# A block's short-convolution branch: first pieces on unnormed tokens, and more pieces ahead of the first projection

## The edit

- Six pieces (NRAW; block 0's c and v) run on `hT` that holds `x * g` without the norm's factor, each chunk cast as it lands: k % 4 == 1 by ScalarE, the others by VectorE. Their product c * v is then multiplied once by `row2`, the factor squared.
- The sums of squares go by pairs: VectorE adds two squared chunks, TensorE adds each pair up in PSUM with fp32 matmuls between the pieces.
- Then `hT` is written again, normed: 12 chunks by VectorE, four by GpSimd (times the row) and ScalarE (times g). Eight pieces (NRAW to NCHASE) follow it chunk by chunk; two of them join at k = 6.
- 12 pieces come next, so that 26 instead of 17 stand ahead of the first projection. Units 0, 5, 6, 9, 13, 14 and 18 lose their extra pieces.
- Slab 0 is asked for ahead of the chunks' end, slabs 1 and 2 when the chunks have landed.
- Window 0: squares go through four buffers instead of two, three of four casts are ScalarE's instead of every other; casts from k = 6 wait until the first block's b pieces are read.

```diff
-NSTART = 5
+NRAW = 6
+NCHASE = 14
+NHEAD = 24
+NVH = 12
+
+HEAD_BANK = (0, 1, 2, 3, 4, 7, 0, 1, 2, 3, 4, 7, 5, 6, 3, 4, 7, 5, 6, 0, 1, 2, 3, 7)
...
-    rest = list(SC[NSTART:])
-    pre = [[rest.pop(0) for _ in range(7)], [rest.pop(0) for _ in range(5)], [rest.pop(0)]]
+    rest = list(SC[NCHASE:])
+    pre = [[rest.pop(0) for _ in range(12)], [rest.pop(0)]]
     plan = [[[], [], []] for _ in range(NU)]
-    for i in range(24):
-        for _ in range(2 if i in (6, 14) else 1):
-            plan[i][0].append(rest.pop(0))
+    for i in range(23):
+        plan[i][0].append(rest.pop(0))
         if i < 22:
             plan[i][1].append(rest.pop(0))
-        if i in (0, 5, 9, 13, 18):
-            plan[i][1].append(rest.pop(0))
-        if i == 0:
-            plan[i][2].append(rest.pop(0))
...
# TensorE
             def first_sums():
-                pe.wait_ge(cv_done, 2)
+                pe.wait_ge(z_done, 6)
                 pe.wait_ge(wacc_done, KC - 1)
...
+            def own_sums(t, first, last):
+                for b in range(2):
+                    mm = pe.matmul(ps[:, 5 + b, :], lhsT=onesf[:, :], rhs=t[:, 512 * b:512 * b + 512], start=first, stop=last)
...
-            pe.wait_ge(macc_done, KC - 1)
             pe.wait_ge(const_done, 8)
-            for b, n in enumerate((512, 512, 4)):
-                pe.matmul(ps[:, 5 + b, 0:n], lhsT=onesf[:, :], rhs=sacc0[:, 512 * b:512 * b + n],
-                          start=True, stop=True).then_inc(result, 1)
-
             wait_slab(("in", 8))
             for k in range(KC):
-                pe.wait_ge(h_done, k + 1)
-                for n in range(NSTART):
...
+                pe.wait_ge(*part_done(raw_cast_v, raw_cast, k))
+                for n in range(NRAW):
+                    head_matmul(n, k)
+                q = k // 2 - 1
+                if k % 2 == 1 and q >= 0:
+                    pe.wait_ge(macc_done, q + 1)
+                    own_sums(sq0[2 * (q % 2)], q == 0, False).then_inc(msum_done, 1)
+            pe.wait_ge(msq_done, KC - 1)
+            own_sums(sq0[2], False, False)
...
+            own_sums(sq0[3], False, True)
...
+            for k in range(KC):
+                if k == 0:
+                    wait_slab(("in", 9))
+                if k < NVH:
+                    pe.wait_ge(h_done, k + 1)
+                else:
+                    pe.wait_ge(ph_done, k + 1 - NVH)
+                for n in range(NRAW, 12):
...
+                    head_matmul(n, k)
+                if k == 6:
+                    wait_slab(("in", 10))
+                    pe.wait_ge(mrs2_done, 2)
+                    for kk in range(k):
+                        for n in range(12, NCHASE):
+                            head_matmul(n, kk)
+                if k >= 6:
+                    for n in range(12, NCHASE):
+                        head_matmul(n, k)
...
# ScalarE
-                elif k >= 3:
-                    act.wait_ge(wacc_done, k - 2)
-                dst = wacc if k == 0 else wsq[k % 2]
+                elif k >= 5:
+                    act.wait_ge(wacc_done, k - 4)
+                elif k >= 2:
+                    act.wait_ge(ph_done, KC - NVH)
+                dst = wacc if k == 0 else wsq[k % 4]
                 act.activation(out=dst[:, :], in_=xf[b][:, :], func=AF.Square).then_inc(wsq_done, 1)
-                if k % 2 == 0:
+                if k == 6:
+                    act.wait_ge(z_done, 3)
+                if k % 4 != 1:
                     act.activation(out=xT[:, k, :], in_=xf[b][:, :], func=AF.Copy).then_inc(x_cast, 1)
...
+                if k % 4 == 1:
+                    act.activation(out=hT[:, k, :], in_=xm[k][:, :], func=AF.Copy, scale=colp(P_G1 + k)).then_inc(raw_cast, 1)
...
+            def last_norm(k):
+                act.wait_ge(pn_done, k + 1 - NVH)
+                act.activation(out=hT[:, k, :], in_=xm[k][:, :], func=AF.Copy, scale=colp(P_G1 + k)).then_inc(ph_done, 1)
+
             chunk_squares(0)
+            last_norm(12)
             chunk_squares(1)
+            last_norm(13)
             scale_weights(0)
+            last_norm(14)
+            last_norm(15)
             scale_weights(1)
...
# VectorE
+            def raw_half(k):
+                dve.wait_ge(xm_in[k], 16)
+                dve.tensor_scalar(out=hT[:, k, :], in0=xm[k][:, :], scalar1=colp(P_G1 + k), scalar2=None,
+                                  op0=ALU.mult).then_inc(raw_cast_v, 1)
...
+            dve.wait_ge(result, RESULT_NO[SC[NRAW - 1]])
+            dve.wait_ge(mrs_done, 2)
+            for k in range(NVH):
                 dve.scalar_tensor_tensor(out=hT[:, k, :], in0=xm[k][:, :], scalar=colp(P_G1 + k),
-                                         in1=own_row(0, WM), op0=ALU.mult, op1=ALU.mult).then_inc(h_done, 1)
+                                         in1=row[:, :], op0=ALU.mult, op1=ALU.mult).then_inc(h_done, 1)
...
+                    dve.tensor_tensor(out=raw_cv[:, :], in0=raw_cv[:, :], in1=row2[:, :], op=ALU.mult).then_inc(cvn_done, 1)
...
             lx_scale(0)
             halo_out(0)
+            scale_weights(2)
             for s in range(3):
                 conv_tap(0, s)
...
# GpSimd
+            load_slab(0)
             pool.wait_ge(xm_in[KC - 1], 16)
-            load_slab(0)
             load_slab(1)
+            load_slab(2)
+            pool.wait_ge(mrs_done, 2)
+            pool.wait_ge(result, RESULT_NO[SC[NRAW - 1]])
+            for k in range(NVH, KC):
+                pool.tensor_tensor(out=xm[k][:, :], in0=xm[k][:, :], in1=row[:, :], op=ALU.mult).then_inc(pn_done, 1)
+            load_slab(3)
```

More of the change, by code:

```diff
@@ L80 @@
 PRE, PLAN = piece_plan()
-PIECES = PRE[0] + PRE[1] + PRE[2] + [p for u in PLAN for s in u for p in s]
+PIECES = PRE[0] + PRE[1] + [p for u in PLAN for s in u for p in s]
 PIECE_NO = {p: n for n, p in enumerate(PIECES)}
@@ L101, in piece_bank @@
     n = PIECE_NO[p]
+    if n < NHEAD - NCHASE:
+        return HEAD_BANK[NCHASE + n]
     if n < THREE:
@@ L147, in piece @@
         return (p, last)
[L149 to L153, removed]
+    order = [piece(p) for p in SC[:NRAW]] + [(("bc0", b), ()) for b in range(3)]
+    order += [piece(p) for p in SC[NRAW:NCHASE] + PRE[0]]
+    order += [(("ws",), ()), (("lx", 0), ()), (("lx", 1), ())]
+    order += [piece(p) for p in PRE[1]]
     for i in range(NU):
@@ L265, in build_program @@
         xm = [at("xm%d" % k, [128, WM], F32, xm_off[k]) for k in range(KC)]
-        sq0 = [at("sqa%d" % i, [128, WM], F32, R_E + 3 * SLAB + 4128 * i) for i in range(2)]
-        sacc0 = at("sacc_m", [128, WM], F32, R_D + O_RS)
+        sq0_off = [R_E + 3 * SLAB, R_E + 3 * SLAB + 4128, R_D + O_RS, R_E + 2 * SLAB]
+        sq0 = [at("sqa%d" % i, [128, WM], F32, sq0_off[i]) for i in range(4)]
+        raw_c = at("raw_c", [128, WM], F32, R_Y + 12288)
+        raw_cv = at("raw_cv", [128, WM], F32, R_Y + 16416)
+        row = at("row", [128, WM], F32, R_Y + 20544)
+        row2 = at("row2", [128, WM], F32, R_Y + 24672)
         xf = [at("xf%d" % i, [128, 1024], F32, R_D + (4096 * i if i < 8 else O_XT + 4096 * (i - 8))) for i in range(10)]
-        wsq = [at("wsq%d" % i, [128, 1024], F32, R_E + 3 * SLAB + 4096 * i) for i in range(2)]
+        wsq = [at("wsq%d" % i, [128, 1024], F32, R_E + 3 * SLAB + 4096 * i) for i in range(4)]
         wacc = at("wacc", [128, 1024], F32, R_D + O_RS)
@@ L341, in build_program @@
         macc_done, h_done = sem("macc_done"), sem("h_done")
+        raw_cast, raw_cast_v, cvn_done = sem("raw_cast"), sem("raw_cast_v"), sem("cvn_done")
+        halo_acc = sem("halo_acc")
+        pn_done, ph_done = sem("pn_done"), sem("ph_done")
         wrs_done, rs_out = sem("wrs_done"), sem("rs_out")
@@ L358, in colp, with part_done, sb_pair @@
             return par[:, c0:c0 + 1]
-        def own_row(c0, c1):
-            return ps[:, 5:8, :].rearrange("p b n -> p (b n)")[:, c0:c1]
+        def part_done(on_act, on_dve, k):
+            return (on_act, k + 1 - (k + 3) // 4) if k % 4 != 1 else (on_dve, k // 4 + 1)
+        def sb_pair(c):
+            return (raw_c, raw_cv) if c == 0 else (sb_c, sb_cv)
         def ps3(b0):
@@ L430, in piece @@
                 n, bk = PIECE_NO[p], piece_bank(p)
-                if n == THREE:
+                if n < NHEAD - NCHASE:
+                    before = max(m for m in range(NCHASE + n) if HEAD_BANK[m] == bk)
+                    name, cnt = evac_count(SC[before])
+                    pe.wait_ge(evac[name], cnt)
+                elif n < NHEAD - NCHASE + 2:
+                    before = max(m for m in range(NHEAD) if HEAD_BANK[m] == bk)
+                    name, cnt = evac_count(SC[before])
+                    pe.wait_ge(evac[name], cnt)
+                elif n == THREE:
                     pe.wait_ge(lx_copied, 8)
-                elif n >= 2:
+                else:
                     name, cnt = evac_count(PIECES[n - (3 if n > THREE else 2)])
@@ L522, in gate_matmul, with halo_sums @@
                 last.then_inc(result, 1)
```

(126 more changed lines are left out.)

74 lines of the change are left out of this document (44 added, 30 removed).

## What the kernel has to compute

```python
def rmsnorm(x, g):
    y = xf * lax.rsqrt(jnp.mean(xf * xf, axis=-1, keepdims=True) + EPS)
    return y * g

h = rmsnorm(x, g_mix)                                  # (2, 4096, 2048)
p = h @ w_in                                           # split in seven parts
xc = causal_dwconv(lru_x, lru_conv_w) + lru_conv_b
y_lru = rg_lru(xc, lru_wa, lru_ba, lru_wx, lru_bx, lru_lambda)
y_lru = (jax.nn.gelu(lru_gate) * y_lru) @ lru_w_out
y_sc = (sc_b * causal_dwconv(sc_c * sc_v, sc_conv_w)) @ sc_w_out
merged = jax.nn.sigmoid(gate_lru) * y_lru + jax.nn.sigmoid(gate_sc) * y_sc
x = x + merged @ w_o
h = rmsnorm(x, g_ffn)
u = causal_dwconv(h @ ffn_w_up, ffn_conv_w)
x = x + (jax.nn.silu(u[..., :D_FF]) * u[..., D_FF:]) @ ffn_w_down
return rmsnorm(x, g_final)
```

## The kernel as it stood

| | |
|---|---|
| time, median of 3 (lowest to highest) | 1940.76 us (1940.32 to 1942.4) |
| profiled execution's own time | 1941.53 us |
| its span (core 6, the slowest; all 1930.1 to 1939.9) | 1939.9 us |
| TensorE matmul busy in the span | 1865.3 us (96%) |
| VectorE, ScalarE, GpSimd busy | 1068.8, 744.5, 109.0 us |
| DMA share, 0 to 20, 20 to 40 us | 0.87, 0.99 |
| DMA share, 40 to 100 us, by tens | 1.02, 1.01, 0.99, 1.01, 0.98, 1.02 |
| DMA share, 100 to 110, 110 to 130 us | 0.79, 0.82 |
| granted TensorE clock, mean of core 6 | 0.997 |

### Its profile

How to read it: one execution, slowest core, us unless ns; L and a number is a source line. 1 busy time by engine, 2 the same in 40 slices (tenths; PEclk the granted TensorE clock), 3 DMA queues, 4 the chain that set the end, 5 groups by cost and what they waited for, 6 DMA issues and landing times.

```text
span 1939.9 us, 30074 instructions; the slowest of 8 cores (1930.1 to 1939.9 us)
## 1 busy us (share of the span) xinstructions
PE 1865.3 (96%) x11582; PEld 1131.9 (58%) x11582; DVE 1068.8 (55%) x1183; ACT 744.5 (38%) x814; POOL 109.0 (6%) x177
## 2 busy tenths in 40 slices
PE   0899999999999999999999999999999999999997
PEld 0555455555566666666666656556565565656565
DVE  4888788888751111123564454563546546354557
ACT  5568797878860110101224313222131221313244
POOL 0000000000000000000000000000000000000025
PEclk9999999999999999999999999999999999999999
DMA  9986845136363344446384444435344342544404
GB/s 268 263 230 138 157 134 109 23 66 109 66 127 77 66 81 93 69 84 117 87 138 79 75 78 75 76 55 97 67 84 80 66 87 49 104 71 82 70 18 174
DMA packets 40173, 193.63 MB, mean 100 GB/s; under 512 B 3936, under 2 KB 16480, under 8 KB 20832
## 3 DMA queue, kind: packets, MB, share of 16 engines
q0 software_dynamic: 18432, 132.65, 39.2%
q1 hardware_dynamic: 21600, 59.05, 9.5%
HBM read 315.94 MB, written 8.39 MB: 167 GB/s over the span
## 4 chain that ended last, share of the span: by engine, by line
PE 91%; DMA 3%; DVE 2%; ACT 2%; issue 1%; SPq 1%; POOL 0%; DVEq 0%; ACTq 0%; POOLq 0%
PE ps L664 31%; PE ps L419 17%; PE ps L684 13%; PE ps L500 11%; PE ps L454 9%; PE ps L620 6%; PE ps L716 2%; PE ps L520 1%; DMA xm<-xmT 1%; DMA xT<-xpT 1%; DMA slab<-w_inp 1%; PE ps L538 1%; PE ps L634 1%; SPq L1487 1%; DVE xr L1398 0%
## 5 line engine op out<-in xcount | busy, mean ns | idle before, releaser
L664 PE MATMUL ps<-h2T,slab 128*128 128x342 bf16 x4128 | 600.6, 307 | 0.0
L664 PEld LDWEIGHTS ps<-h2T,slab 128*128 128x128 bf16 x4128 | 399.9, 97 | 200.5 <-issue 2.9
L684 PE MATMUL ps<-gated,slab 128*128 128x512 bf16 x1152 | 250.1, 379 | 0.0
L454 PE MATMUL ps<-hT,slab 128*128 128x342 bf16 (+1 forms) x1456 | 226.6, 310 | 4.7 <-ACT sb_c L802 2.1
L1385 DVE TENSOR_TENSOR xr<-ps,xr 128x1024 f32<-128x1024 f32 x144 | 172.2, 1220 | 97.5 <-PE ps L684 97.5
L419 PE MATMUL ps<-hT,slab 128*128 128x342 bf16 x1488 | 223.2, 308 | 0.0
L1353 DVE SCALAR_TENSOR_TENSOR acv<-upv,par_s,acv 128x1024 f32<-128x1024 f32 x88 | 112.8, 1281 | 194.7 <-ACT acv L994 194.6
L454 PEld LDWEIGHTS ps<-hT,slab 128*128 128x128 bf16 x1456 | 142.8, 98 | 87.1 <-issue 8.0
L684 PEld LDWEIGHTS ps<-gated,slab 128*128 128x128 bf16 x1152 | 112.8, 98 | 134.6
L419 PEld LDWEIGHTS ps<-hT,slab 128*128 128x128 bf16 x1488 | 144.8, 97 | 73.4
L1353 DVE SCALAR_TENSOR_TENSOR acg<-upg,par_s,acg 128x1024 f32<-128x1024 f32 x88 | 112.8, 1281 | 117.8 <-ACT acg L994 117.7
(11 more groups left out here) (143 smaller groups left out, 1821.0 us busy)
## 6 DMA issues: line engine op xcount, KB each, us to landing
slab<-w_up POOLq DMA_DIRECT2D x44, 1024.0 KB, 8.4
slab<-w_inp POOLq DMA_DIRECT2D x36, 1024.0 KB, 10.1
slab<-w_dn POOLq DMA_DIRECT2D x22, 1024.0 KB, 10.2
xt<-xw SPq DMA_DIRECT2D x16, 1024.0 KB, 9.6
xm<-xmT SPq DMA_DIRECT2D x16, 514.0 KB, 15.3
xs<-xmT SPq DMA_DIRECT2D x48, 171.0 KB, 7.1
xf<-xpT SPq DMA_DIRECT2D x16, 512.0 KB, 17.4
wst<-w_lx SPq DMA_DIRECT2D x8, 1024.0 KB, 13.3
```

What stands on the lines that cost most here:

```text
L454: last = pe.matmul(ps[:, bk, 0:c1 - c0], lhsT=wv[:, k, w0:w0 + 128], rhs=hT[:, k, c0:c1], start=(k == 0), stop=(k == KC - 1))
L664: last = pe.matmul(ps[:, 3 * wi + g, 0:GW], lhsT=wv[:, k, wi * 128:wi * 128 + 128], rhs=h2T[:, g, k, :], start=(k == 0), stop=(k == KC - 1))
L684: last = pe.matmul(ps[:, d0 + nb, :], lhsT=wd[cl // 2][:, cl % 2, m * 128:(m + 1) * 128], rhs=gated[H % 2][:, cl, nb * 512:(nb + 1) * 512] ...
```

## On the chip

The edit cost 1.5% of the run time.

| | before | after |
|---|---|---|
| time, median | 1940.54 us | 1971.78 us |
| ratio, with 95% interval | | 1.0154 (1.0134 to 1.0173) |
| span of the profiled execution, slowest core | 1939.9 us | 1966.7 us |
| TensorE, VectorE, ScalarE, GpSimd busy | 1865.3, 1068.8, 744.5, 109.0 us | 1889.9, 1070.4, 756.6, 122.1 us |
| TensorE idle in the span | 74.6 us | 76.8 us |

A forecast was written before the change was run, and what follows sets the result against it. TensorE lacks inputs in the head and is full from about 110 us; 21.4 us more pieces done, less a projection 8 us later, gain 13 us, of which 1 or 2 may return: 1928 us, within 1920 to 1937.

The forecast's parts named there:

- The fp32 sums lie in the idle time: Head, while chunks land: nine added pair sums on TensorE, about 1.9 us each, 17 us, nearly all in idle time.
- the 3.97 us that it named: Time of the old fp32 sums in the head, from which each new 512-column pair was priced at about 1.9 us.
- VectorE's 12 norms take 14.4 us: Head: 12 norms, priced from 19.22 us for 16, fit beside TensorE's second set of eight pieces.
- The eight pieces that follow the norms run from 56 to 76, the projection starts at 108: Head: second set has 19 us of matmuls; projection comes 8 us later with 21.4 us more done, 13 us gained.
- The step from one to the other: Head, from the eight pieces' end to the projection: 12 pieces, 29 us, and a few microseconds for the fourth slab.
- the start near 56, set by the slab's landing: Head: slabs 1 and 2, issued after the last chunk, need about 14 us, so the second eight pieces start near 56.
- slab 0 makes the chunks land 6 us later: Head, DMA engines full until 100 us: slab 0 ahead of the chunks delays the last chunk by an estimated 6 us.
- Nothing behind the head changes, 1 or 2 us are given back: Behind the head: units carrying two pieces instead of three leave VectorE little slack, which may return 1 or 2 us.
- TensorE as full from about 110 us on: Behind the head: TensorE busy 40.00 of 40.00 us, so matmul work done when that state begins is what counts.
- The prediction's own way to no gain: Window 1's data and casts at pace of full DMA queues, VectorE, ScalarE: projection near 118, longer xT wait, about 1941 us.

## Review

### Why the prediction was wrong, and what the runs showed

The prediction was 1928 us, 13 us faster; the kernel became 30 to 31 us slower (ratio 1.0154, 1.0134 to 1.0173). The main cause is that the normed own tokens, from which everything in the head (the time up to the first projection) follows, came 19 us later (62.64 against 43.44) and then more slowly: the sums of squares had been tied into a chain with the pieces through TensorE, and GpSimd's share of the norms held VectorE up. With the squares added on VectorE alone, and one fp32 sum at the end, the ratio fell to 1.0069 (1.0048 to 1.0091), about 16 us; with also all norms on VectorE and two weight halves scaled early it fell to 1.0042 (1.0027 to 1.0057), 21 us. So moving the sums is shown to be worth half of the loss, and the three edits together two thirds; the further 5 us lie within the intervals, and the share of norms and weights rests on the traces.

1. **"The fp32 sums lie in the idle time": this step failed, and weighs most.** The forecast put nine sums of 17 us in all into time that TensorE would otherwise idle, at no cost. Their size came out right, nine times 1.88 us, but by luck as far as the forecast's own working goes: the 3.97 us that it named are for 1028 columns, and one new sum has 1024, which makes some 36 us for nine. The new sums were shorter because the old one, behind 37.5 us without matmuls, ran slower: 1061 ns for one recorded matmul (median) against 592 ns. And in the time they were to fill they were not free: TensorE could begin only when slab 0 had landed, at 17.1 us, and from there each chunk costs it 0.96 us for six matmuls and 0.94 us for its half of a pair sum, 30 us for 16 chunks, so that the end could not lie before 47. Beyond that the steps formed a loop. Squares waited for the buffer that the sum frees, ScalarE's cast stood behind the squares, the pieces behind the cast, the next sum behind the pieces: 9.6 us for four chunks, and the last sum at 60.28, 19.5 us behind the last chunk's landing at 40.77. In the kernel before the sums began 37.50 us into the run, 3 us after the last chunk had landed, and ended at 41.5. With the squares added on VectorE the first norm moved from 62.64 to 50.27 us; with only ScalarE's cast put ahead of the squares the loop's period shrank to 8.33 us. The first of these edits also takes 15 us of matmuls from TensorE. How the gain divides between that work and the loop no single run shows; by the bound of 47 us, an estimated 13 us of the last sum's delay belong to the loop. That waits matter even where the work stays is shown by the kernel in which TensorE kept all nine sums, while the cast went ahead of the squares, VectorE did all norms and two weight halves were scaled early: its ratio was 1.0066 (1.0037 to 1.0095), 17 us below the change.

2. **"VectorE's 12 norms take 14.4 us": failed.** They took from 62.64 to 86.7 us, with some other work of 1.7 between. One norm takes 1.28 us undisturbed, and up to 3.39 us beside a GpSimd product, which takes 3.34 us itself. Without GpSimd's four products eight norms took 9.68 instead of 15.57 us, with the same operands, and TensorE's eight following pieces ended at 85.3 instead of 95.3. Handing four of 16 norms to GpSimd took 5.1 us off VectorE (four at 1.28) and cost it 8.0 (its first ten took 20.2 instead of 12.2). The Trainium skill, "SBUF — State Buffer", section "Who interferes with whom", says that a VectorE instruction with two SBUF inputs contends with a GpSimd instruction that reads SBUF, and calls the pair of ports that they share an exclusive lock. The trace agrees: before, the norms read the row from PSUM and GpSimd computed nothing; after, both their tensor inputs are in SBUF, and single norms stretch to about the length of a GpSimd product.

3. **The clock was left out.** The prediction priced all matmuls as in the full stretches. After the change the granted clock was 0.78 between 60 and 70 us, 0.50 between 70 and 80 (the level of 1.2 GHz), 0.87 between 80 and 90, and 0.91 and 0.89 in the stretches 130 to 150 and 150 to 180, behind or among waits of 0.7 to 7 us. TensorE's busy time grew by 24.6 us; 13 us of this are the sums (16.9 less the old 3.97), so an estimated 12 us are matmuls at a lower clock or stretched by it. The Trainium skill, "TensorE: Matmul & The Clock Gate", section "HAM oscillation — how this bites in real kernels", describes a kernel whose short bursts of matmuls each start at the lower clock behind a wait for a DMA. The trace agrees in part: here the waits were for other engines, the burst right behind the wait of 3.62 us still ran at the full rate (five matmuls in 1.05 us), and those behind the next waits ran at the lower one (six in 1.87 us). This share was not isolated in a run.

4. **"The eight pieces that follow the norms run from 56 to 76, the projection starts at 108": both late.** Measured 64.2 to 95.3 and 126.8. The step from one to the other held better (31.5 against 32 us). With the squares added on VectorE, all norms there and the weight halves early, the eight pieces ran from 57.8 to 78.7 and the projection stood at 111.9; so the start near 56, set by the slab's landing, was read nearly rightly, and the delay came from the two failed steps. That slab 0 makes the chunks land 6 us later fits the profile of the change (40.77 against 34.78). In the profiles of the edited kernels, mostly of other cores, the last chunk landed 5 to 9 us later than before (40.1 to 43.8), and no run had slab 0 behind the chunks.

5. **"Nothing behind the head changes, 1 or 2 us are given back": failed.** The forecast took TensorE as full from about 110 us on by a stretch that begins at 220; between 180 and 220 it was busy for 35.5 of 40 us in the kernel before. The prediction's own way to no gain had full DMA queues and the pace of VectorE and ScalarE put the projection near 118 and lengthen the wait for xT. Only a part of this happened: the projection came at 126.8, the wait for xT was 4.0 against 3.6 us, and the DMA share fell to 0.54 between 70 and 80 us and 0.27 between 90 and 100, before it came back to 1.03 between 110 and 130. But window 0 did go at VectorE's pace. VectorE adds its squares in 34 us, from 98.1 to 132.2 us, where before it did so from 66.7 to 99.8: in its order they stand behind the norms and the reads of the following pieces. TensorE reached the projection, waited 3.7 us for these sums, and then 6.6 and 1.6 us in unit 1, where the weight halves 4 and 5 came late. From the projection to window 1 the changed kernel took 118.8 us; the kernel before took 109.1 with three more pieces, 7.3 us, in it: 17 us lost. Behind the start of window 1 another 4.6 us went; 2.4 of them are longer waits for VectorE and ScalarE, in units that had less matmul work (7.4 against 5.0 us). With VectorE scaling the two weight halves early as before, the 6.6 us wait went and 3.3 us came back as a wait for ScalarE; window 1 started 3 us earlier and the total was not clear of the change's own interval.

What stays open: with the sums, the norms and the weight halves mended the kernel still took 1.0042 (1.0027 to 1.0057) of the time before. Its trace shows where: 4.8 us of wait for window 0's sums, the fp32 sum over them at 3.45 instead of 1.88 us, 3.3 us for ScalarE in unit 1, and 5 us after the start of window 1. In the same trace VectorE sits idle for 8.46 us ahead of the read of a piece's bank while sums of window 0 stand behind that read in its order. That this order is what delays window 0 was not tried, nor was the head with slab 0 behind the chunks.

### What to carry to other kernels

- Filling an engine's idle time is free only if nothing on the critical path is made to wait for it. Before moving work into a load phase, follow who frees each buffer: here the norm's statistics ended 7 us behind the last load (34.78 to 41.5) before, and 20 us behind it (40.77 to 60.6) once they ran in a loop through three engines.
- Ask which event everything behind follows from (here the first norm) and price the change by when that event comes. TensorE had nine pieces more behind it at the projection, but VectorE's sums for window 0 had moved back by 31 us (first one at 66.7 before, at 98.1 after), and TensorE then waited for them and for what followed them.
- Sharing an elementwise pass between VectorE and GpSimd needs the price of both beside each other, not of each alone: four products of 3.34 us on GpSimd slowed ten norms on VectorE from 12.2 to 20.2 us.

### What was not expected of the hardware

- The granted clock stood at 0.50 from 66 to 82 us, and in the 10 us from 70 to 80 TensorE was still 6.44 us busy by the record; in the kernel before, the lowest 10 us of the head had 0.83, with 7.95 us busy. Waits of a few us so cost more than their own length, as the matmuls after them ran slower: the fp32 sum of window 0 took 2.36 us after a wait of 3.68 us, where before, without a wait, it took 1.88.
- GpSimd's product of 1028 fp32 columns took 3.34 us, where the 1001 ns of its 384-column sums in the kernel before, taken by width, give an estimate of 2.7; the VectorE norms it met were stretched from 1.28 to as much as 3.39 us.
- Cores fall in two groups in the profiled execution of the changed kernel, 1956.7 to 1958.7 us and 1965.4 to 1966.7 us (before, they spread from 1930.1 to 1939.9). On a core of the first group (core 3) the 12 pieces ahead of the projection ran as one block, on one of the second (core 2) they waited 2.67 us for a slab, and slab 0 itself landed at 15.5 and 16.6 us. Why the transfers differ from core to core was not followed.
